# Expert stages without the unread products between the chunks, except in the last quad of each stage

### What does this kernel compute?

```python
def expert_chunk(args):
    xc, e = args
    gate, up = jnp.split(jnp.matmul(xc, w_up[e]), 2, axis=-1)
    return jnp.matmul(jax.nn.silu(gate) * up, w_down[e])
...
y = y_rows.reshape(-1, d)[dest] * weights[order][:, None].astype(h.dtype)
out = jnp.zeros((t, d), h.dtype).at[tok].add(y)
```

### What was edited?

The unread products are now issued only where `closing` is set, which is the last quad of each expert stage. Before, they were issued in every quad but the first.

```diff
                 def quad(i, chunk_at, opening=False, closing=None):
                     def spin(b, n=SPINS):
 
-                        if not opening:
+                        if closing:
                             for _ in range(n):
                                 pe.matmul(ps[:, b, 0:TOK], ident, x[:, 0, 0:TOK],
                                           start=True, stop=True, skip_group_check=True)
```

### Where does the old version spend its time?

How to read it: one execution, slowest core, us unless ns; L and a number is a source line. 1 busy time by engine, 2 the same in 40 slices (tenths; PEclk the granted TensorE clock), 3 DMA queues, 4 the chain that set the end, 5 groups by cost and what they waited for, 6 DMA issues and landing times.

```text
span 1630.3 us, 25071 instructions
## 1 busy us (share of the span) xinstructions
PE 1554.6 (95%) x10678; PEld 1033.4 (63%) x10678; DVE 476.7 (29%) x928; ACT 264.3 (16%) x667; POOL 75.7 (5%) x138
## 2 busy tenths in 40 slices
PE   9998999999989999999999999899999999999999
PEld 7855655565555676465556555455888688758874
DVE  4951000000000313440000000001436788246642
ACT  1021000000000212210000000001232343321331
POOL 0000000000000000000000000000000532101220
PEclk9999999999999999999999999999999999999999
DMA  9789999999999962599999999999334233334420
GB/s 389 303 349 383 426 426 430 427 428 428 428 427 427 425 270 103 185 372 425 428 428 427 428 428 427 428 427 427 134 129 155 95 113 131 128 115 148 151 104 26
DMA packets 39813, 502.50 MB, mean 308 GB/s; under 512 B 4416, under 2 KB 4672, under 8 KB 7104
## 3 DMA queue, kind: packets, MB, share of 16 engines
q1 hardware_dynamic: 39744, 501.52, 74.7%
HBM read 500.45 MB, written 1.05 MB: 308 GB/s over the span
## 4 chain that ended last, share of the span: by engine, by line
PE 80%; DVE 7%; DMA 6%; SPq 3%; ACT 2%; issue 2%; another core or an unknown queue 0%; DVEq 0%; ACTq 0%
PE ps L965 14%; PE ps L990 12%; PE ps L1425 10%; PE ps L827 8%; PE ps L1054 6%; PE ps L859 6%; DMA apart<-in_expert_up 6%; PE ps L944 3%; PE ps L1013 3%; SPq L642 3%; DVE arena L2396 2%; PE ps L1382 2%; PE ps L1210 2%; PE ps L1231 2%; ACT arena L1870 1%
## 5 line engine op out<-in xcount | busy, mean ns | idle before, releaser
L965 PE MATMUL ps<-x_tok,tables_sb 128*128 128x256 f32 x1216 | 304.2, 393 | 0.0
L965 PEld LDWEIGHTS ps<-x_tok,tables_sb 128*128 128x128 f32 x1216 | 219.9, 190 | 103.7 <-issue 77.9
L990 PE MATMUL ps<-ring,arena 128*32 128x256 f32 x3056 | 183.5, 382 | 7.4 <-ACT arena L1870 5.9
L827 PE MATMUL ps<-spare,ring 128*128 128x256 f32 x768 | 167.1, 380 | 1.1 <-DVE spare L2273 1.1
L2512 DVE TENSOR_TENSOR arena<-arena,ps 128x128 f32<-128x128 f32 x64 | 18.4, 288 | 493.7 <-ACT arena L1875 493.7
L827 PEld LDWEIGHTS ps<-spare,ring 128*128 128x128 f32 x768 | 145.5, 190 | 21.5 <-DVE spare L2273 1.3
L990 PEld LDWEIGHTS ps<-ring,arena 128*32 128x32 f32 x3056 | 90.3, 109 | 92.7 <-issue 29.2
L1425 PE MATMUL ps<-ring 128*128 128x256 f32 x480 | 110.6, 383 | 0.0
L1054 PE MATMUL ps<-arena 128*32 128x512 f32 x768 | 92.3, 598 | 14.1 <-ACT arena L1870 14.1
L1425 PEld LDWEIGHTS ps<-ring 128*128 128x128 f32 x480 | 89.5, 190 | 16.7 <-issue 4.6
L859 PE MATMUL ps<-ring,arena 128*128 128x512 f32 x224 | 98.6, 595 | 1.1 <-DVE arena L2448 0.6
(11 more groups left out here) (312 smaller groups left out, 1511.0 us busy)
## 6 DMA issues: line engine op xcount, KB each, us to landing
ring<-in_expert_up SPq DMA_DIRECT2D x90, 2048.0 KB, 40.2
ring<-in_stream SPq DMA_DIRECT2D x43, 2048.0 KB, 8.5
arena<-in_expert_down SPq DMA_DIRECT2D x32, 2048.0 KB, 40.2
apart<-in_expert_up SPq DMA_DIRECT2D x16, 2048.0 KB, 43.6
arena<-in_expert_down SPq DMA_DIRECT2D x32, 1024.0 KB, 41.0
tables_sb<-in_expert_up SPq DMA_DIRECT2D x16, 2048.0 KB, 41.9
spare<-in_expert_down SPq DMA_DIRECT2D x16, 2048.0 KB, 40.2
ring<-in_expert_up SPq DMA_DIRECT2D x6, 1024.0 KB, 7.0
```

What stands on the lines that cost most here:

```text
L827: ins = pe.matmul(o, w[:, k, m * P:(m + 1) * P], xT[:, k, :], start=(k == 0), stop=(k == KT - 1))
L965: pe.matmul(ps[:, b, 0:TOK], ident, x[:, 0, 0:TOK], start=True, stop=True, skip_group_check=True)
L990: ins = pe.matmul(ps[q * SLOTS:(q + 1) * SLOTS, 4 + e % 2, 0:TOK] .rearrange("p (g n) -> p g n", g=2), xg[:, 4 * half + k, e * SLOTS:(e + ...
```

### How fast was the old version?

| what | value |
|---|---|
| time, median of 3 runs | 1635.89 us (1633.2 to 1636.18) |
| profiled execution: time, span | 1632.03 us, 1630.3 us |
| TensorE busy | 1554.6 us, 95% of the span |
| unread products, line 965 | 304.2 us busy, 1216 records |
| one up chunk (line 990), one down chunk (line 1054), at full clock | 1.93 us, 1.92 us |
| four unread products after a chunk (line 965) | 1.99 us |
| gather (line 944), putting back (line 1013) | 3.74 us, 3.70 us |
| DMA in the first expert stage, 163 to 576 us | 426 to 428 GB/s, share 1.01 |
| mean granted TensorE clock | 0.996 |

### What was predicted before the run?

The prediction took the weights, loaded at 428 GB/s, to pace the expert stages. A 1.5 us later chunk 7 in the last quad, twice for two stages, gave 2.9 us more and a forecast of 1638.8 us, range 1634 to 1649.

### What happened to the run time?

New time over old: 1.002, so close to no change.

The changed kernel takes 1637.27 us, the median of 20 runs, against 1633.97 us for the kernel before, also of 20 runs. The ratio is 1.002 with a 95% interval of 1.0013 to 1.0027: about 3.3 us slower. The profiled execution took 1635.77 us with a span of 1634.0 us, 3.7 us more than the one of before.

A forecast was written before the change was run, and what follows sets the result against it.

The forecast's parts named there:

- the weights pace the stage from the first quad to the last: Expert stages: weight loads at 428 GB/s, DMA share 1.01, set the pace; without the products TensorE only waits longer.
- nothing can be won: Last quad: the pair lands near 522.7, TensorE took chunk 6 at 524.09, so at most 1.4 us can be won.
- the slow clock in the quads between is hidden: Quads between: a chunk at 1.2 GHz takes 3.64 us and one arrives every 4.9 us, so no cost.
- the last quad would begin some 7 us early, idle about 5 us and take chunk 7 at 529.8 instead of 528.31: Last quad, first stage: idling ahead of chunk 6 lowers the clock, making chunk 7 1.5 us later.
- the fifth product after chunk 6: Last quad: a product counted as 0.4 us more before chunk 7, on top of 6.7 us from the pair's landing at 522.7.
- the second stage loses another 1.5 us: Second expert stage: the first stage's 1.5 us delay was taken to occur again, 2.9 us for both.
- the two stages' ends are the whole sum: Whole kernel: only the delays in the last quads of the two expert stages were counted, 2.9 us.
- The total of 2.9 us: Both expert stages: chunk 7 of the last quad 1.5 us later, taken twice.
- The strongest way to a clearly slower time: Last quad: clock stays low behind the pair, 19 us of work take 38; both stages 15 us late, 1651 us.

### Why was the prediction right, and where it missed?

The main cause of the loss of 3.3 us: without the products TensorE reaches the last quad (the last four experts) of each expert stage 6.5 to 8.2 us earlier, but not its weights, which come at 428 GB/s at a DMA share of 1.01 with or without the change. It then idles 5.5 us ahead of chunks 6 and 7 of the last quad (the last two chunks of up weights, waited for together), its granted clock is 0.50 behind the wait, the 1.2 GHz level, and chunk 6 takes 3.64 us in the first stage and 3.25 us in the second instead of 1.93. With that one gap filled by ten unread products in each stage the kernel took 0.9997 of the time before (0.9988 to 1.0007), and with sixteen such products ahead of the last quad 1.0004 (0.9991 to 1.0016); the changed kernel took 1.002. How much of the 3.3 us this gap makes is less sure than that it is the main cause: in the profiled executions the second stage ended 2.09 us late, and 1.69 us more came behind it, in the state space stage.

Point by point:

- That the weights pace the stage from the first quad to the last, and that nothing can be won: right for the end of the stage, as the DMA share was 1.01 before and after. In the early quads of the kernel before, TensorE set the pace itself. It took chunk 6 every 54.84 us and waited only for ScalarE ahead of it:

```profile
239.61 1.93 PE L990 MATMUL ps<-tables_sb,arena 128*32 128x256 f32 x32 [0.44 <-ACT arena L1870]
...
294.45 1.93 PE L990 MATMUL ps<-tables_sb,arena 128*32 128x256 f32 x32 [0.45 <-ACT arena L1870]
```

So it used up a lead that the weights had, and waited for a pair only in the sixth and seventh quads, 58.83 us apart. The changed kernel waited for every pair from the third quad on, and the pairs came 58.8 us apart.

- That the slow clock in the quads between is hidden: right. The kernels with the gap filled and with the last quad started late keep those waits and slow chunks, and their times (0.9997 and 1.0004) can't be told from that of the kernel before.
- That the last quad would begin some 7 us early, idle about 5 us and take chunk 7 at 529.8 instead of 528.31: right for the mechanism. It began 8.2 us early, idled 5.47 us and took chunk 7 at 529.85. That the number fits so closely is luck, as two small errors cancel. The pair landed at 523.20 and not at 522.7, and from chunk 6 to chunk 7 it took 6.65 us and not 7.1; the fifth product after chunk 6 was not a further 0.4 us.
- That the second stage loses another 1.5 us: this step missed. The stage added 0.54 us (it ended 2.09 us later than before and had begun 1.55 us later), since there the clock came back sooner and chunk 7 began 5.54 us after chunk 6. The trace of the kernel before had a row on this that the prediction did not use, when it doubled the first stage's figure. In its second stage chunk 7 of the seventh quad began 6.01 us after chunk 6, where the first stage had 6.67:

```profile
1052.29 3.64 PE L990 MATMUL ps<-tables_sb,arena 128*32 128x256 f32 x32 [4.42 <-DMA apart<-in_expert_up]
...
1058.30 1.93 PE L990 MATMUL ps<-apart,arena 128*32 128x256 f32 x32
```

- That the two stages' ends are the whole sum: this missed too, in the one execution that was profiled. There 1.69 us of the difference arose in the state space stage, where the clock fell behind narrow products. It is not shown to belong to the change. The clock fell at another place of that stage in the kernel that only had its loop cut and keeps all its products (29.49 us for 128 products that take 27.87), and there also in the kernel with the last quad started late (30.31 us), whose time is that of the one before; with the gap filled it fell at neither place, and neither did it in the kernel before with its products left out of the seventh quad alone and its loop cut, which took 1.003. One profile of each kernel can't tell how often it falls.

The total of 2.9 us was thus close to the measured 3.3 in part by luck. In the profiled execution the terms were 1.54, 0.54 and 1.69 us, which make up the 3.7 us between the two spans, and not 1.5 and 1.5. The kernel before had a gap of the same kind as well: 4.43 us ahead of the pair in its seventh quad, with a chunk of 3.64 us behind it, in both stages. Counted from the landing of that pair to the start of chunk 7 in the last quad, the changed kernel needed 65.51 and 64.44 us in the two stages, the kernel before 64.46 and 63.79, the one with the gap filled 63.10 and 63.13. By this count the change cost 1.70 us, and filling the gap that it left in the last quad brought 3.72 us. The kernel with the last quad started late needed 65.60 and 63.11 us: in its first stage the sixteen products made TensorE itself late, so there it won nothing by this count. Before the change the last such gap thus lay in the seventh quad, and after it there is one in the last.

The strongest way to a clearly slower time was that the clock would not come back behind the pair. It did: the gather behind the pair took 3.74 us in the seventh quad, as at the upper level. (The price named for it, 7.5 us a stage, was not what its own terms give: 41 less 33.8 is 7.2.)

The Trainium skill, "TensorE: Matmul & The Clock Gate", section "HAM oscillation — how this bites in real kernels", tells of a loop whose wait for the next slice of an operand lowers the clock so that each group of products starts slow. The trace agrees: the wait ahead of the pair was 6.0 to 7.6 us in the quads without products from the third on, and chunk 6 behind it took 3.52 to 3.64 us. What that cost is another matter here: where the next weights come later than even a slow chunk ends, it cost nothing that could be measured, and it cost time only in the last quad of each stage, behind which no further weights are waited for.

### What carries over to other kernels?

Where transfers pace a stage, as here, unread products between the pieces were worth nothing in the middle, and leaving them out gained nothing either. They count in the last stretch, between the last wait for data and the end of the stage: look there for the last long idle time of TensorE, and fill just that one (here ten products of 0.45 us in each stage brought the time from 1.002 to 0.9997 of the kernel before). An engine that arrives earlier at data that is not there yet may leave later; and a control that only rewrites the loop is needed before a variant with a rewritten loop is read.

### What was not expected of the hardware?

The clock was also lower behind shorter waits that came one after the other. In the seventh quad of the changed kernel, behind waits of 2.41, 2.12 and 2.79 us, an up chunk took 2.68, 3.42 and 3.60 us, with a granted clock of 0.72, 0.51 and 0.50 over most of it; two chunks among them, behind waits of 1.48 and 1.20 us, took 1.93 us at 1.00. In the last quad, with products between, waits of 0.5 to 0.6 us left each chunk at 1.93 us.

The clock also fell without any waiting, behind narrow products. In the state space stage 32 products of 16 columns run for 3.64 us with no idle time, and behind them the granted clock was 0.50 for some 3 us in the changed kernel, 1.00 in the kernel before. That the narrow products are the cause was not tried.

The kernel before spreads over 7 us from run to run, and its clock spreads with it: of 26 runs side by side the fastest took 1630.13 us at a mean granted clock of 0.998, the slowest 1637.37 us at 0.993. A difference of 3 us in a kernel of this length therefore needs many runs.

Writing one quad out behind its loop, with the same instructions run in the same order, cost 1.0022 (1.001 to 1.0033), about 3.6 us, and in the trace one distance between pairs of chunks grew from 58.8 to 60.3 us in the first stage and to 60.45 in the second. The cause stays open.
